# A bidirectional encoder layer: opening re-interleaved, weight splits moved, keys and queries of a score level stored crosswise

## What was changed

Five parts. (1) x is loaded ahead of the first stream block; the stream begins with two modulation blocks, summed on VectorE, and the six others go to TensorE in pairs (2,3), (4,5), (6,7); VectorE also takes the high half of weight block 0, and scales and splits chunks two at a time. (2) TensorE runs a chunk's high-by-low term between the sums and the columns of the next pair. (3) Later modulation blocks change places in the stream and on VectorE. (4) Blocks used raw no longer hold up the splits behind them (their SPLIT_AT is 0), and the low halves of the second and third FFN blocks are taken at the first output piece. (5) For a level, one XB buffer now holds the keys (first half of each block of 2s tokens for forward, second for backward) and the other the queries, so that a head's scores are one product of 128 columns in place of two of 64; each difference is taken in two halves.

```diff
--- before.py
+++ after.py
 NADA1, NADA = 8, 24
-ADA_PE = (0, 1, 3, 4, 6, 7)
-ADA_PAIR = {0: 0, 3: 1, 6: 2}
-STREAM = [("w", 0)] + [("ada", e) for e in range(NADA1)] + [("w", 1)] + [("ada", e) for e in range(8, 11)]
-STREAM += [("w", 2)] + [("ada", e) for e in range(11, 15)] + [("w", n) for n in (3, 4, 5, 6)] + [("ada", 15), ("w", 7), ("w", 8)]
-STREAM += [("ada", 16), ("ada", 17), ("w", 9), ("ada", 18), ("w", 10), ("ada", 19)] + [("w", n) for n in range(11, 16)]
+ADA_PE = (2, 3, 4, 5, 6, 7)
+ADA_PAIR = {2: 0, 4: 1, 6: 2}
+STREAM = [("ada", 0), ("ada", 1), ("w", 0)] + [("ada", e) for e in range(2, NADA1)] + [("w", 1)] + [("ada", e) for e in range(8, 11)]
+STREAM += [("w", 2)] + [("ada", e) for e in range(11, 14)] + [("w", n) for n in (3, 4, 5, 6)] + [("ada", 14), ("w", 7), ("w", 8), ("w", 9)]
+STREAM += [("ada", 15), ("ada", 16), ("w", 10), ("ada", 17), ("ada", 18), ("ada", 19)] + [("w", n) for n in range(11, 16)]
 STREAM += [("ada", 20), ("w", 16), ("ada", 21), ("w", 17), ("ada", 22), ("w", 18), ("w", 19), ("ada", 23)]
 STREAM += [("w", n) for n in range(20, NP)]
 
 
-ADA_OUT = {8: 1.1, 9: 1.2, 10: 1.3, 11: 1.4, 12: 1.5, 13: 1.6, 14: 1.7, 15: 6.9, 16: 7.2, 17: 7.3, 18: 8.9, 19: 9.9,
+ADA_OUT = {8: 1.1, 9: 1.2, 10: 1.3, 11: 1.4, 12: 1.5, 13: 1.6, 14: 6.9, 15: 7.5, 16: 8.8, 17: 8.9, 18: 9.4, 19: 9.7,
            20: 15.1, 21: 16.1, 22: 16.8, 23: 17.5}
...
         if _e[1] in P_UP[1:4]:
-            _ahead = _e[1] - P_PR[3 + _e[1] - P_UP[0]] if _e[1] < P_UP[3] else _e[1] - P_OUT[0]
-        SPLIT_AT.append(max(_e[1] - _ahead, _from))
+            _ahead = _e[1] - (P_PR[-1] if _e[1] == P_UP[1] else P_OUT[0])
+        SPLIT_AT.append(0 if _e[1] in RAW_ONLY else max(_e[1] - _ahead, _from))
         _free.append((_e[1] + 1, _k))
     elif _e[1] < NADA1:
-        _free.append((_e[1] / NADA1, _k))
+        _free.append((_e[1] / NADA1 - (_e[1] < 2), _k))
     else:
...
 NTH_POOL = [sum(SLOT[("w", q)] == SLOT[("w", n)] and low_split(q) < COLS and q not in RAW_ONLY for q in range(n + 1)) for n in range(NP)]
-LOW_AT = [min(a + 1, n) for n, a in enumerate(SPLIT_AT)]
+LOW_AT = [P_OUT[0] if n in P_UP[1:3] else min(a + 1, n) for n, a in enumerate(SPLIT_AT)]
 
...
     if p in P_OUT:
-        return 0
+        return P_UP[2] - P_OUT[0] if p == P_OUT[0] else 0
     return 3 if p in P_PR[:-1] else 0 if p == P_PR[-1] else 2 if p == P_NQ[0] or p >= NA_AT + NA_STEPS - 2 else 0
...
                         sp.wait_ge(mg_ready, 2)
-                if s == 1:
+                if s == 0:
                     for k in range(4):
...
 
+        def level_half(l, d, half):
+
+            s = LEVELS[l]
+            return blocks(XB[(2 * l + (d != half)) % 4][:, :, :], s)[:, :, :, half * s:(half + 1) * s]
+
         def level_diff(engine, l, d):
 
             v, r = px_view(d, LEVELS[l])
-            own(engine, engine.tensor_tensor(blocks(XB[(2 * l + d) % 4][:, :, :], LEVELS[l]), v, r, ALU.subtract), diff_ready[d])
+            for half in range(2):
+                c = slice(half * LEVELS[l], (half + 1) * LEVELS[l])
+                own(engine, engine.tensor_tensor(level_half(l, d, half), v[:, :, :, c], r[:, :, :, c], ALU.subtract), diff_ready[d])
 
...
                                 pool.wait_ge(qd_in, 1)
-                            if l > 1:
-                                pool.wait_ge(pg_done, PG_AT[f"lv{l - 2}"])
+                            if l:
+                                pool.wait_ge(pg_done, PG_AT["base"] if l == 1 else PG_AT[f"lv{l - 2}"])
                             level_diff(pool, l, 0)
...
             def level_scores(l):
-                s = LEVELS[l]
 
                 def pairs(h, tile, rows):
-                    xf, xb = XB[2 * l % 4][rows, tile, :], XB[2 * l % 4 + 1][rows, tile, :]
-                    cut = lambda ap: ap.rearrange("p (b t) -> p b t", t=2 * s)
-                    to = cut(PG[:, head_cols(h)])
-                    pe.matmul(to[:, :, s:], xf, cut(xf)[:, :, s:], start=True, stop=True)
-                    return pe.matmul(to[:, :, 0:s], xb, cut(xb)[:, :, 0:s], start=True, stop=True)
+                    return pe.matmul(PG[:, head_cols(h)], XB[2 * l % 4][rows, tile, :], XB[2 * l % 4 + 1][rows, tile, :],
+                                     start=True, stop=True)
                 return pairs
...
             pe.wait_ge(c_ready, 1)
-            modulation_sums(0)
-            pe.wait_ge(rstd1, 1)
-            modulation_columns(0)
             weights(0)
             for k in range(KD):
+                first_products(k, False)
                 if k + 2 in ADA_PAIR:
                     modulation_sums(k + 2)
-                first_products(k, False)
+                first_products(k, True)
                 if k + 2 in ADA_PAIR:
                     modulation_columns(k + 2)
-                first_products(k, True)
             pe.wait_ge(mod_read, len(ADA_PAIR))
...
 
-            modulation_rows(0)
             for k in range(KD):
                 act.wait_ge(xs_ready, k + 1)
                 F(HS[:, k, :], XT[:, k, :], ACT.Identity, bias=MOD[:, k:k + 1]).then_inc(h_hi, 1)
-                if k + 2 in ADA_PAIR:
-                    modulation_rows(k + 2)
+                if k + 1 in ADA_PAIR:
+                    modulation_rows(k + 1)
                 if k == 5:
...
             def level_exp(l):
-                s = LEVELS[l]
-                for q in (2 * l, 2 * l + 1):
-                    act.wait_ge(diff_ready[q % 2], l + 1)
-                    x = blocks(XB[q % 4][:, :, :], s)
-                    step(F(x[:, :, :, 0:s], x[:, :, :, 0:s], ACT.Exp, scale=-1.0))
-                    own(act, F(x[:, :, :, s:], x[:, :, :, s:], ACT.Exp), exp_ready)
+                for d in range(2):
+                    act.wait_ge(diff_ready[d], 2 * l + 2)
+                    step(F(level_half(l, d, 0), level_half(l, d, 0), ACT.Exp, scale=-1.0))
+                    own(act, F(level_half(l, d, 1), level_half(l, d, 1), ACT.Exp), exp_ready)
 
...
 
-                if e in ADA_PAIR:
+                if e:
                     dve.wait_ge(mod_done, ADA_PAIR[e] + 1)
                     two = lambda ap, at: ap[:, at:at + 16].rearrange("p (h e) -> p e h", e=8)[:, e:e + 2, :]
                     own(dve, tt(two(MOD, 0), PM[:, 0:4].rearrange("p (e h) -> p e h", h=2), two(PRM, PC_BADA), ALU.add), mod_read)
-                n = 2 if e in ADA_PAIR else 1
-                if e not in ADA_PE or e in ADA_PAIR:
-                    step(stt(SCL[:, 0, e:e + n], MOD[:, 8 + e:8 + e + n], 1.0, PRM[:, PC_N1 + e:PC_N1 + e + n], ALU.add, ALU.mult))
+                step(stt(SCL[:, 0, e:e + 2], MOD[:, 8 + e:10 + e], 1.0, PRM[:, PC_N1 + e:PC_N1 + e + 2], ALU.add, ALU.mult))
 
...
                 step(stt(o, LB[:, 1, 0:4], CK[:, CK_MA + v:CK_MA + v + 1], o, ALU.mult, ALU.add))
+            ada_rows(0)
+            ada_rows(1)
+            dve.wait_ge(raw_ld[slot_of(0)], 16 * NTH_LOAD[("w", 0)])
+            dve.tensor_copy(high_cols(0, 0, COLS), RAW[slot_of(0)][:, :]).then_inc(hi_done, 1)
             low_part(dve, 0)
+            modulation(0)
             dve.wait_ge(rstd1, 3)
 
             def scaled_chunk(k):
 
-                if k not in ADA_PE:
-                    ada_rows(k)
-                modulation(k)
+                if k in ADA_PAIR:
+                    modulation(k)
                 own(dve, stt(XT[:, k, :], XT[:, k, :], SCL[:, 0, k:k + 1], RSTD[:, :], ALU.mult, ALU.mult), xs_ready)
 
-            scaled_chunk(0)
-            for k in range(KD):
-                if k + 1 < KD:
-                    scaled_chunk(k + 1)
-                dve.wait_ge(h_hi, k + 1)
-                own(dve, stt(HS[:, KD + k, :], XT[:, k, :], MOD[:, k:k + 1], HS[:, k, :].bitcast(F32), ALU.add, ALU.subtract), h_lo)
-                if k == 6:
+            for k in range(0, KD, 2):
+                scaled_chunk(k)
+                scaled_chunk(k + 1)
+                for j in (k, k + 1):
+                    dve.wait_ge(h_hi, j + 1)
+                    own(dve, stt(HS[:, KD + j, :], XT[:, j, :], MOD[:, j:j + 1], HS[:, j, :].bitcast(F32), ALU.add, ALU.subtract), h_lo)
+                if k == 4:
                     low_part(dve, 1)
...
                 s = LEVELS[l]
-                for q in (2 * l, 2 * l + 1):
-                    dve.wait_ge(exp_ready, q + 1)
-                    x = blocks(XB[q % 4][:, :, :], s)
-                    a, b = (K0, Q) if q % 2 == 0 else (Q, K1)
-                    step(tt(x[:, :, :, 0:s], x[:, :, :, 0:s], blocks(a[:, :, :], s)[:, :, :, 0:s], ALU.mult))
-                    own(dve, tt(x[:, :, :, s:], x[:, :, :, s:], blocks(b[:, :, :], s)[:, :, :, s:], ALU.mult), x_ready)
+                for d in range(2):
+                    dve.wait_ge(exp_ready, 2 * l + d + 1)
+                    for half, m in ((0, Q if d else K0), (1, K1 if d else Q)):
+                        x, c = level_half(l, d, half), slice(half * s, (half + 1) * s)
```

(16 more changed lines are left out.)

## The program it belongs to

```python
mod = c_act @ w_ada[l] + b_ada[l]                 # 6 x 1024, from one vector c
shift1, scale1, gate1, shift2, scale2, gate2 = jnp.split(mod[:, None, :], N_MOD, axis=-1)
h = rmsnorm(x, norm1_w[l]) * (1.0 + scale1) + shift1
p = h @ w_in[l]
...
# within a chunk of the linear attention, b = cumsum(log_a):
scores = jnp.einsum('bhnid,bhnjd,bhnijd->bhnij', q, k, decay)   # decay = exp(b_i - b_j), j <= i
o_intra = jnp.einsum('bhnij,bhnjv->bhniv', scores, v)
# forward and backward in time, the two are summed
...
x = x + gate1 * (merged @ w_out[l])
h = rmsnorm(x, norm2_w[l]) * (1.0 + scale2) + shift2
ff = (jax.nn.silu(h @ w_ffn_gate[l]) * (h @ w_ffn_up[l])) @ w_ffn_down[l]
return rmsnorm(x + gate2 * ff, final_norm_w)
```

## Where the time went without the edit

| what | before |
|---|---|
| median of 3 runs | 609.95 us |
| profiled execution, its own time | 609.68 us |
| its span, slowest of 8 cores (595.5 to 607.9) | 607.9 us |
| TensorE busy | 558.3 us (92%), 3780 instructions |
| VectorE busy | 403.8 us (66%), 614 instructions |
| ScalarE busy | 320.6 us (53%), 414 instructions |
| moved by DMA | 117.90 MB, mean 194 GB/s |
| TensorE busy from 0 to 39 us / 39 to 60 / 60 to 76 / 76 to 103 | 21.74 / 20.80 / 12.94 / 23.27 us |
| TensorE, VectorE busy from 301 to 358 us (the levels) | 57.00, 43.45 us |
| TensorE busy from 475 to 503 us (out, first FFN block) | 20.71 us of 28 |
| VectorE's longest wait in the opening, for PM of TensorE | 20.5 us |

### Its profile

One profiled execution on the slowest core, in us unless ns is written; L12 is line 12 of the kernel. 1 busy time (PEld: TensorE's weight loads), 2 busy tenths in 40 slices (PEclk: granted clock), 3 DMA queues, 4 the chain that ended last, 5 costly groups with the idle time before them and its releaser, 6 DMA issues.

```text
span 607.9 us, 9519 instructions; the slowest of 8 cores (595.5 to 607.9 us)
## 1 busy us (share of the span) xinstructions
PE 558.3 (92%) x3780; PEld 490.2 (81%) x3780; DVE 403.8 (66%) x614; ACT 320.6 (53%) x414; POOL 12.4 (2%) x11
## 2 busy tenths in 40 slices
PE   3869798999999979999999999899989969999995
PEld 1248797888877778899999999688988859999884
DVE  4067766477666655487677954655779348888894
ACT  5543343333325363664734336667896167878871
POOL 0000000000000000002021100000000000000000
PEclk9979898999999989999999999899999997999998
DMA  8966885302120713307233049998589997999900
GB/s 251 331 186 187 263 275 210 138 10 71 35 70 10 256 47 139 139 1 222 88 116 139 9 140 291 344 325 314 170 323 293 342 333 273 327 341 333 360 22 35
DMA packets 21940, 117.90 MB, mean 194 GB/s; under 512 B 2168, under 2 KB 6664, under 8 KB 9096
## 3 DMA queue, kind: packets, MB, share of 16 engines
q1 hardware_dynamic: 21896, 117.30, 57.3%
HBM read 116.76 MB, written 0.53 MB: 193 GB/s over the span
## 4 chain that ended last, share of the span: by engine, by line
PE 71%; DVE 9%; DMA 9%; ACT 6%; issue 4%; SPq 1%; DVEq 0%; ACTq 0%
PE BANK L587 47%; DMA RAW<-in_stream 5%; PE PG L688 5%; DMA XT<-in_xt 3%; DVE RAW L1264 3%; PE PM L699 3%; DVE LO L537 2%; ACT HI L920 2%; PE PG L712 2%; PE BANK L610 2%; PE PG L733 2%; PE PG L760 2%; PE PG L734 2%; PE BANK L644 1%; PE PV L769 1%
## 5 line engine op out<-in xcount | busy, mean ns | idle before, releaser
L537 DVE TENSOR_TENSOR LO<-RAW,HI 128x2048 fp32r<-128x2048 f32 (+1 forms) x73 | 164.3, 2262 | 31.4 <-ACT HI L920 24.4
L587 PE MATMUL BANK<-HI,HS 128*128 128x256 f32 x880 | 165.2, 289 | 7.8 <-ACTq L996 4.3
L920 ACT ACTIVATE HI<-RAW 128x2048 fp32r<-128x2048 f32 (+1 forms) x73 | 137.9, 1895 | 32.0 <-DMA RAW<-in_stream 22.6
L587 PEld LDWEIGHTS BANK<-HI,HS 128*128 128x128 f32 x880 | 139.4, 195 | 10.4 <-ACTq L996 4.7
L587 PE MATMUL BANK<-LO,HS 128*128 128x256 f32 x440 | 125.6, 285 | 0.0
L587 PE MATMUL BANK<-HS,HI 128*128 128x512 f32 (+1 forms) x384 | 111.7, 369 | 2.4 <-DVE LO L537 2.4
L587 PEld LDWEIGHTS BANK<-LO,HS 128*128 128x128 f32 x440 | 85.7, 195 | 0.0
L587 PEld LDWEIGHTS BANK<-HS,HI 128*128 128x128 f32 x384 | 70.3, 190 | 13.0 <-DVE LO L537 2.6
L587 PE MATMUL BANK<-HS,LO 128*128 128x512 f32 (+1 forms) x192 | 70.1, 365 | 0.0
L587 PE MATMUL BANK<-HI,H2H 128*128 128x256 f32 x168 | 49.6, 295 | 4.6 <-DVE LO L537 4.6
L1264 DVE CUSTOM_DVE_ANT_0 RAW<-RAW,CB 128x1024 f32<-128x1024 f32 x36 | 44.1, 1225 | 12.6 <-DMA RAW<-in_stream 11.5
(11 more groups left out here) (269 smaller groups left out, 828.3 us busy)
## 6 DMA issues: line engine op xcount, KB each, us to landing
RAW<-in_stream SPq DMA_DIRECT2D x100, 1024.0 KB, 8.0
XT<-in_xt SPq DMA_DIRECT2D x4, 1024.0 KB, 15.8
BIAS<-in_bias SPq DMA_DIRECT2D x8, 320.0 KB, 9.6
RAW<-in_stream SPq DMA_DIRECT2D x2, 512.0 KB, 5.4
G<-gate_rows SPq DMA_DIRECT2D x2, 512.0 KB, 11.4
CSTG<-in_cst SPq DMA_DIRECT2D x1, 640.0 KB, 9.6
CB<-in_c SPq DMA_DIRECT2D x1, 512.0 KB, 3.8
XO<-in_xo SPq DMA_DIRECT2D x1, 512.0 KB, 10.6
```

What stands on the lines that cost most here:

```text
L537: ins = engine.tensor_tensor(part(LO, k, *c), part(RAW, k, *c), high_cols(p, *c).bitcast(F32), ALU.subtract)
L587: last = pe.matmul(to, l, r, start=(k == 0 and m == 0), stop=(k == n - 1 and m == 2))
L920: F(high_cols(p, 0, width), part(RAW, k, 0, width), ACT.Copy).then_inc(hi_done, 1)
```

## Expected

TensorE was taken to set the pace almost everywhere, except the opening, a chain of transfers and VectorE work. Terms: 609.95 - 15 (opening) - 6.5 (levels) - 3.5 (output products) = 585; predicted 586 us, between 578 and 598.

## On the chip

The edit saved 1.5% of the run time.

The changed kernel took 601.0 us (median of 4 runs, 599.95 to 602.29) beside 609.86 us (609.20 to 612.56): ratio 0.9852, 95% interval 0.9825 to 0.9879. That is 8.9 us, where 24 had been forecast, and outside the stated range. The profiled execution took 599.95 us; its slowest core spans 598.1 us. In some executions of the experiments one or both dies (cores 0 to 3 and 4 to 7) ran at a lower granted clock (0.80 to 0.95 on a core's mean against 0.96 to 0.99), and the comparisons leave these cores out, so that one whole run each is left of the splits alone, of the change without them and of the low half of the first gate piece taken earlier, and no whole run of the last kernel.

A forecast was written before the change was run, and what follows sets the result against it.

The forecast's parts named there:

- the opening: Start of the kernel up to the low half for the first gate piece: 15 us of path saved.
- x sooner by about 3 us: Opening: with x issued ahead of the first weight block, it should land about 3 us sooner.
- The first pass: Products with weight block 0: VectorE works in pairs, 4 x 5.2 us, so the pass ends some 15 us earlier.
- The first gate piece at about 87 instead of 103: End of the opening: its low half, paced by six row-sum pairs of 2.9 us and their transfers, done at about 87.
- Levels 6.5 us: Seven levels' score products: up to 7 x 1.28 = 9 us saved, counted as 6.5 for extra VectorE and GpSimd issues.
- Output products 3.5 us: Second FFN block: the 4.61 us wait for its low half goes; 3.5 us gained, as work moves ahead of the residual.
- The rival: Opening stays transfer-bound, VectorE starts late, levels wait for VectorE and GpSimd: about 613 us; chances 0.03 same, 0.03 slower.

The follow-up runs named there:

- the last kernel: The changed kernel with the low half of weight block 1 taken on VectorE after the last pair of chunks; 611.9 to 620.8 us, no whole run left.

## Afterwards

### Why the prediction was wrong

**The direction was right, the size was not.** 586 us (578 to 598) was forecast, 601.0 measured: 8.9 us gained instead of 24. The main cause of the gain is one that the forecast had made the smallest: the high and low halves of the FFN's weight blocks are now split early enough. With this part alone the kernel took 601.34 us (a single run) against 610.27; with the rest of the change and without it, it took 612.07 us (a single run), where the kernel before took 611.32 to 612.83. The main cause of the shortfall is the opening, put at 15 us: the re-ordered stream and first pass alone made the kernel slower, 613.64 us, ratio 1.006 (1.003 to 1.0091).

**x sooner by about 3 us: right.** ScalarE's last squares of x start at 21.1 us instead of 24.3, and the high half of the first chunk, which follows the norm, at 34.75 instead of 37.65 (medians over eight cores).

**The first pass (the products with weight block 0) 15 us sooner, by VectorE's 4 x 5.2 us: this is the step that failed.** It counted the wrong engine. TensorE has 192 products there at a spacing of 0.12 us, 23 us, and three times sums (1.85) and columns (0.80), together 31 us without a wait or a stretch at half clock. From its first product at 36 us the pass could not end before 67, and before the change it had ended at 72.9, by the median of the cores. VectorE's pairs of chunks start 9 to 12 us apart and not 5.2, as VectorE waits for the columns that TensorE makes for the next pair (3.0 us ahead of the third pair on every core). The pass ended at 75.05, as late as on the slower half of the cores before (74.9 to 75.4), since the low half of weight block 1 (2.29 us, behind ScalarE's 1.91) now stood ahead of the last pair of chunks on every core and left TensorE idle for 2.8 us. With that low half put behind the last pair, the pass ended at 71.4.

**The first gate piece at about 87 instead of 103: wrong for the same reason, one link on.** Its low half was ready at 103.4 us. It comes after six blocks of row sums on VectorE, and the forecast took their transfers as free to run ahead. They were not: modulation block 10 reuses the buffer of the first weight block and waited 14.1 us for the end of the first pass, as it had before the change (11.4 to 13.9), and the blocks behind it waited too. With the low half taken after three of the six blocks, TensorE's wait there (up to 4.7 us) vanished on all cores and a later piece started at 174.75 instead of 178.80 us. That the path hangs on this low half was true only to a small extent: TensorE waited for it for 0 to 3.0 us over the cores of the kernel before. On the slowest core TensorE was busy for 57.0 of the 64 us from 39 to 103 us, which left 7 us to win there, not 15.

**Levels 6.5 us: right in mechanism, mis-sized.** The seven levels' score products now run as half as many products of twice the width. Alone this took the kernel to 606.37 us from 610.27, ratio 0.994 (0.9914 to 0.9966), and the stretch from the base scores to the last level went from 63.8 to 60.3 us (60.0 with the whole change, where the numbers that follow were read). The saving on TensorE, put at up to 9 us, came nearly whole: a level's products take 1.63 to 1.70 us from start to start where they took 2.91, and TensorE is busy for 8.1 us less. (The forecast wrote 16 products against 8; the traces have 32 against 16, the base scores too, and its difference of times holds either way.) The mis-sized term is what comes back. It allowed 2.5 us, and TensorE now waits 4.3 us for VectorE, whose work in the stage grew from 49.6 to 54.7 us. Of these 5.1 us only 1.0 is the one more issue per level that the forecast named (2 x 0.56 us where the whole difference cost 0.96). Some 3.4 are the 28 products of VectorE, unchanged in number and shape: 0.56 us each alone, 1.1 us and more while GpSimd takes a difference, and in the changed kernel more of them meet GpSimd. That GpSimd is the cause is read from which products were long, and that each level ends on VectorE from the waits and the chain; no run took work off either engine. The page "VectorE: DVE Perf Modes" of the Trainium skill (section on the TRN2 errata) says that an operation reading SBUF pays a fixed extra per instruction; the trace agrees in that two halves take 0.16 us more than the whole.

**Output products 3.5 us: mis-sized the other way.** The FFN up blocks lost 6.95 us. The forecast took TensorE's wait for the low half of the second FFN block (4.61 us) and subtracted a cost of the work put ahead of the residual. That cost did not arise: TensorE's wait for the norm of the residual is 2.7 us before and after. And it left out the clock: behind the wait TensorE ran at 0.50 of full speed (1.2 GHz of its 2.4) on every core, and within these blocks the lower clock cost TensorE 2.8 us before and 0.8 after (medians of eight cores); after, it falls only once, behind the 2.7 us wait for the norm. So 4.6 us of wait and 2.0 of clock make 6.6 of the 6.95; the rest stays unexplained. The page "TensorE: Matmul & The Clock Gate" of the Trainium skill (Part 1, the HAM clock gate) says that the throttled state is the default and activity releases it; in this case's rows the clock is down after TensorE had stood almost idle (0.24 us busy in 4) and full once it had worked again.

**The rival** named for no gain or a loss, at about 613 us, held in half. The opening gained nothing, and VectorE did come late to its first chunk: the norm was ready at 31.1 us and VectorE turned to the chunk at 33.46, behind the copy and the low half of weight block 0. But TensorE's own work bounds the first pass, and not transfers. In the levels TensorE waits for VectorE, as it said, though this only made the gain smaller; and the splits, which it did not speak of, kept the sum negative.

### What to carry to other kernels

Before a stage is said to end sooner, add up the work of every engine in it, TensorE's own products too: the engine that waits in the old trace may be close behind the one that sets the pace. With a ring of buffers, follow each transfer back to the last reader of its buffer; a block that waits for the end of a pass cannot run ahead of it, and with one issuing queue nor can anything behind it. A short pass placed ahead of a critical link in an engine's order can cost more than its own length: here 2.3 us of work, and what it waited for, ended the first pass 3.7 us later than the same work put behind the link. An idle spell of TensorE can cost the wait and then the clock behind it. Moving a pass on one engine can lengthen passes on another that it now meets: VectorE's products grew beside GpSimd's differences.

### What the runs showed of the hardware

A product of 64 columns costs nearly as much as one of 128: their records are 272 to 274 and 275 ns long (medians by line), the weight loads 188 to 190 ns in both. From start to start, 32 records of 64 columns with their weight loads took 2.91 us and 16 of 128 took 1.63 to 1.70, so 0.09 and 0.10 us each: halving the number saved nearly half of the time. No run parts the load from the product. The page "TensorE: Matmul & The Clock Gate" of the Trainium skill (section on LDWEIGHTS) says that a load's time goes by the columns of the stationary operand, which are 128 in both; the trace agrees.

A product of two tiles on VectorE (128 x 384 elements) takes 0.56 us, and 1.1 to 1.7 us where a difference on GpSimd runs beside it, in the kernel before (2 of 28 in the levels) as in the changed one.

Cores of one chip reach the end of the first pass in two groups in the kernel before, 70.4 to 70.9 us (cores 0, 2, 4, 6) and 74.9 to 75.4 us (1, 3, 5, 7), and which cores are in the slow group changes from run to run. The cores of the slow group are those on which the transfer of weight block 1 lands late, at about 65 us instead of 62, and TensorE waits 2.1 to 2.5 us for ScalarE behind it. A comparison of the slowest cores of two profiles thus mixes the change with that spread; a median over eight cores that falls between two groups is no core's time either, and the length of a stage, core by core, is the safer reading.
